# Last output product and router by column halves, a second bank for the value products, and longer stand-in runs

## The diff under test

The value products of head pairs 0 to 4 go to two banks in turn (0, 0, 1, 0, 1) in place of one, and wait for the copy two back; the value product of pair 0 is issued behind the suffix sums of pair 1. In the output product, the last four row blocks for tokens 128 to 255 are computed for columns 0 to 511 first and then for columns 512 to 1023. Each half is added, transposed and copied by itself, into buffers of its own for the second token tile, and the router products are issued as: second tile, first half; first tile; second tile, second half. The sum of squares of the second tile is taken by halves. The stand-in runs change from 2, 8 and 3 to 0, 10 and 5, with 2 more behind the first gather, and the splits of unit U_MOE + 1 move in the order of ScalarE and VectorE.

```diff
--- before.py
+++ after.py
@@ -108,7 +108,7 @@
 FIRST_QUARTERS = (0, 2, 1, 3)
 LIST_BANK = 7
 Z_BANK = [4, 6, 2, 4, 6, 2, 4, 6]
-VALUE_BANK = [0, 0, 0, 0, 0, 2, 4, 6]
+VALUE_BANK = [0, 0, 1, 0, 1, 2, 4, 6]
 
 
 
@@ -158,8 +158,8 @@
         before = sb("before", [P, P])
         ones = sb("ones", [P, P])
         iota = sb("iota", [P, P])
-        rrow = sb("rrow", [P, SEQ])
-        rrow2 = sb("rrow2", [P, SEQ])
+        xT_last = sb("xT_last", [P, 2 * SEQ])
+        rrow, rrow2 = xT_last[:, 0:SEQ], xT_last[:, SEQ:2 * SEQ]
         diag = sb("diag", [P, TT, P])
         onehot_r = sb("onehot_r", [P, TT, P], F32R)
         onehotT = sb("onehotT", [P, TT, P], F32R)
@@ -242,6 +242,7 @@
         act_flat = act_sb[:, :, :].rearrange("p a n -> p (a n)")
         actT_flat_hi = actT_hi[:, :, :].rearrange("p a n -> p (a n)")
         actT_flat_lo = actT_lo[:, :, :].rearrange("p a n -> p (a n)")
+        xT = ((hTf[:, 0, :], hTf[:, 1, :]), (act_flat, xT_last[:, :]))
 
         def two(row):
 
@@ -269,6 +270,7 @@
         ident_done, const_done = sem("ident_done"), sem("const_done")
         vecT_ps, vecT_done = sem("vecT_ps"), sem("vecT_done")
         y0_done, x_ready = sem("y0_done"), sem("x_ready")
+        y1_left = sem("y1_left")
         std_done, rstd_done, rrow_ps, rrow_done = sem("std_done"), sem("rstd_done"), sem("rrow_ps"), sem("rrow_done")
         diag_done = sem("diag_done")
         tr_done = sem("tr_done")
@@ -729,9 +731,7 @@
 
             def x_columns(t):
                 act.wait_ge(tr_done, TR_NORMS - 4 + 2 * t + 2)
-                if t == 1:
-                    act.wait_ge(logits_ps, 1)
-                act.activation(hTf[:, 1, :], ps[:, 2 * t + 1, :], ACT.Copy).then_inc(xT_a, 1)
+                act.activation(xT[t][1], ps[:, 2 * t + 1, :], ACT.Copy).then_inc(xT_a, 1)
 
             def x_high(t):
                 act.wait_ge(rstd_done, 3 + t + 1)
@@ -745,13 +745,18 @@
             square(3, 0, two(hflat_hi[:, 0:D]))
             deviation_of(0)
             x_columns(0)
-            split(U_MOE + 1, halves=(0,))
             x_high(0)
-            split(U_MOE + 1, halves=(1,))
+            act.wait_ge(x_ready, 11)
+            act.activation(hflat_hi[:, 0:512], x[:, 1, 0:512], ACT.Square, accum_out=ssq_c[:, 0, 1:2])
+            act.drain()
+            act.activation(bias_c[:, 1:2], ssq_c[:, 0, 1:2], ACT.Identity, bias=eps_col, scale=1.0 / D)
+            split(U_MOE + 1)
             act.wait_ge(x_ready, 12)
-            square(3, 1, two(hflat_hi[:, 0:D]))
+            act.activation(hflat_hi[:, 512:1024], x[:, 1, 512:1024], ACT.Square, accum_out=ssq_c[:, 1, 1:2])
             x_columns(1)
-            deviation_of(1)
+            act.drain()
+            act.activation(std[:, 3, 1:2], ssq_c[:, 1, 1:2], ACT.Sqrt, bias=bias_c[:, 1:2],
+                           scale=1.0 / D).then_inc(std_done, 1)
             x_high(1)
             act.preload_act_table(ACT.Exp)
             split(U_MOE + 2, halves=(0,))
@@ -1136,9 +1141,7 @@
             def x_columns(t):
 
                 dve.wait_ge(tr_done, TR_NORMS - 4 + 2 * t + 1)
-                if t == 1:
-                    dve.wait_ge(logits_ps, 1)
-                dve.tensor_copy(hTf[:, 0, :], ps[:, 2 * t, :]).then_inc(xT_v, 1)
+                dve.tensor_copy(xT[t][0], ps[:, 2 * t, :]).then_inc(xT_v, 1)
 
             def inverse_of(t):
 
@@ -1154,17 +1157,19 @@
 
             x_columns(0)
             inverse_of(0)
+            dve.wait_ge(y1_left, 1)
+            dve.tensor_tensor(x[:, 1, 0:512], x[:, 1, 0:512], ps[:, 2, :], ALU.add).then_inc(x_ready, 1)
+            x_low(0, 0)
+            x_columns(1)
+            dve.wait_ge(half_used, 2 * (U_WO + 3) + 2)
+            dve.tensor_tensor(x[:, 1, 512:1024], x[:, 1, 512:1024], ps[:, 3, :], ALU.add).then_inc(x_ready, 1)
+            x_low(0, 1)
             split(U_MOE + 1, halves=(0,))
-            x_low(0, 0)
-            x_low(0, 1)
-            add_result(U_MOE - 1, 2, 1)
-            x_columns(1)
-            split(U_MOE + 1, halves=(1,))
             inverse_of(1)
             dve.wait_ge(rstd_done, 5)
             dve.wait_ge(logits_ps, 2)
             for t in range(TT):
-                dve.tensor_scalar(logits[:, t], ps[:, 6, NE * t:NE * (t + 1)], rstd[:, 3, t:t + 1], None, ALU.mult)
+                dve.tensor_scalar(logits[:, t], ps[:, (6, 4)[t], 0:NE], rstd[:, 3, t:t + 1], None, ALU.mult)
             dve.drain()
 
             mine = logits.unsqueeze(3).to_broadcast([P, TT, NE, NE])
@@ -1226,6 +1231,7 @@
             one_hots(0)
             x_low(1, 0)
             x_low(1, 1)
+            split(U_MOE + 1, halves=(1,))
 
             dve.wait_ge(count_ps, 1)
             dve.tensor_scalar(over, ps[:, 6, 0:NE], P + 0.5, None, ALU.is_gt)
@@ -1613,10 +1619,10 @@
             def weighted_values(c):
 
                 pe.wait_ge(p_done, c + 1)
-                if c == 0:
-                    pe.wait_ge(kq_copied, 7)
+                if c in (0, 2):
+                    pe.wait_ge(kq_copied, 7 + c // 2)
                 elif c <= 4:
-                    pe.wait_ge(o_copied, c)
+                    pe.wait_ge(o_copied, (c + 1) // 2 if c < 4 else 3)
                 for b in range(2):
                     for h in range(2):
                         rows = slice(HD * h, HD * (h + 1))
@@ -1650,10 +1656,12 @@
             queries(2, (0,))
             scores(2)
             for r in range(1, KT + 2):
-                if r >= 2:
+                if r > 2:
                     weighted_values(r - 2)
                 if r <= KT:
                     suffix_sums(r - 1)
+                if r == 2:
+                    weighted_values(0)
                 if r == 1:
                     queries(2, (1,))
                 elif r + 1 < KT:
@@ -1671,25 +1679,40 @@
                     out_rows(1, 1, 0)
                     out_rows(1, 0, 1)
                     out_rows(1, 1, 1)
-            k_rows_last([(U_WO + 2, 4, False), (U_WO + 3, 6, False)], late_left, lambda: transposes(3, 0), at=1)
-
-            def logits_of(t):
+            def logits_of(t, kts=range(KT)):
 
                 pe.wait_ge(rw_done, 1)
-                for kt in range(KT):
+                for kt in kts:
                     if kt == 0:
                         pe.wait_ge(xT_v, t + 1)
                     if kt == 4:
                         pe.wait_ge(xT_a, t + 1)
-                    last = pe.matmul(ps[:, 6, NE * t:NE * (t + 1)], hTf[:, kt // 4, P * (kt % 4):P * (kt % 4 + 1)],
+                    last = pe.matmul(ps[:, (6, 4)[t], 0:NE], xT[t][kt // 4][:, P * (kt % 4):P * (kt % 4 + 1)],
                                      rw[:, kt, :], start=(kt == 0), stop=(kt == KT - 1))
-                last.then_inc(logits_ps, 1)
-
+                if kt == KT - 1:
+                    last.then_inc(logits_ps, 1)
+
+            late = [(2 * (U_WO + 2) + n, 4 + n) for n in range(4)]
+            for number, kt in late:
+                last = rows_product(half(number), late_left(kt, 0), (0, 1), False, kt == KT - 1)
+            last.then_inc(y0_done, 1)
+            for number, kt in late:
+                if kt == 5:
+                    transposes(3, 0)
+                last = product(ps[:, 2, :], mix_left(kt, 1), weights(ring(number).start, 512), False, kt == KT - 1)
+            last.then_inc(y1_left, 1)
+            for number, kt in late:
+                if kt == 6:
+                    pe.wait_ge(x_ready, 11)
+                    transpose_quarter(2)
+                product(ps[:, 3, :], mix_left(kt, 1), weights(ring(number).start + 512, 512), False,
+                        kt == KT - 1).then_inc(half_used, 1)
+            logits_of(1, range(4))
+            pe.wait_ge(x_ready, 12)
+            transpose_quarter(3)
             logits_of(0)
-            transposes(3, 1)
-            keep_warm_r(2)
-            logits_of(1)
-            keep_warm_r(8)
+            logits_of(1, range(4, KT))
+            keep_warm_r(10)
 
             pe.wait_ge(sel_done, 1)
             pe.matmul(ps[:, 7, 0:NE], before_r[:, :], sel_r[:, 0], start=True, stop=True)
@@ -1697,7 +1720,7 @@
             pe.matmul(ps[:, 7, NE:2 * NE], before_r[:, :], sel_r[:, 1], start=False, stop=True).then_inc(pos_ps, 1)
             pe.matmul(ps[:, 6, 0:NE], ones_r[:, :], sel_r[:, 0], start=True, stop=False)
             pe.matmul(ps[:, 6, 0:NE], ones_r[:, :], sel_r[:, 1], start=False, stop=True).then_inc(count_ps, 1)
-            keep_warm_r(3)
+            keep_warm_r(5)
 
             def gather_first(b):
 
@@ -1736,6 +1759,7 @@
 
             pe.wait_ge(oneh_done, 1)
             gather_first(0)
+            keep_warm_r(2)
             pe.wait_ge(tbl_done, 1)
             final_item = pe.value_load(table_i[0:1, 4:5], min_val=NE - 1, max_val=MAX_ITEMS - 1)
             gather_first(1)
```

## The computation

```python
def stick_breaking_attention(q, k, v):        # in blocks of 128 queries
    z = jnp.einsum('bqhd,bshd->bhqs', qb, kb) * scale
    log_1m_beta = jnp.where(causal, jax.nn.log_sigmoid(-z), 0.0)
    suffix = lax.cumsum(log_1m_beta, axis=3, reverse=True) - log_1m_beta
    attn = jnp.where(causal, jnp.exp(jax.nn.log_sigmoid(z) + suffix), 0.0)
    outs.append(jnp.einsum('bhqs,bshd->bqhd', attn.astype(vb.dtype), vb))

def moe_swiglu(h, w_router, w_gu, w_down):
    logits = (h @ w_router).astype(jnp.float32)
    top_val, top_idx = lax.top_k(logits, TOP_K)
    top_w = jax.nn.softmax(top_val, axis=-1)
    gates = jnp.sum(jax.nn.one_hot(top_idx, N_EXPERTS) * top_w[..., None], axis=1)
    for e in range(N_EXPERTS):
        y = y + gates[:, e:e + 1] * swiglu(h, w_gu[e], w_down[e])

x = x + o @ b_w_o[j]                          # last output product
h = rms_norm(x, g_ffn[i])
x = x + moe_swiglu(h, ...)
return rms_norm(x, g_final)
```

## Where the time went without the edit

| | before |
|---|---|
| median of 3 runs | 1191.74 us (1191.62 to 1191.80) |
| profiled execution: its time, its span | 1192.38 us, 1190.6 us |
| TensorE (PE) busy | 1173.5 us, 99% of the span |
| TensorE weight loads (PEld) busy | 990.3 us, 83% |
| VectorE (DVE) busy | 964.8 us, 81% |
| ScalarE (ACT) busy | 834.3 us, 70% |
| GpSimd (POOL) busy | 67.7 us, 6% |
| chain that ended last, by engine | PE 97%, DVE 1%, ACT 1%, DMA 1% |
| mean granted TensorE clock | 0.994 |
| DMA | 359.18 MB, 302 GB/s |

### Profiler output for the unedited kernel

How to read it: one execution, slowest core, us unless ns; L and a number is a source line. 1 busy time by engine, 2 the same in 40 slices (tenths; PEclk the granted TensorE clock), 3 DMA queues, 4 the chain that set the end, 5 groups by cost and what they waited for, 6 DMA issues and landing times.

```text
span 1190.6 us, 18832 instructions
## 1 busy us (share of the span) xinstructions
PE 1173.5 (99%) x5898; PEld 990.3 (83%) x5898; DVE 964.8 (81%) x1083; ACT 834.3 (70%) x946; POOL 67.7 (6%) x110
## 2 busy tenths in 40 slices
PE   8999999999998999999999999999999999999997
PEld 8998888887897888888888888888888888888885
DVE  5876655556656679899999999999999999989996
ACT  6445544445656578788788788888878878878885
POOL 1000000000000051000000001001001001000000
PEclk9999999999999989999999999999999999999999
DMA  8672756567440499999999999999999999999980
GB/s 250 200 259 88 231 188 199 176 219 275 152 167 1 138 400 394 388 378 386 389 383 372 389 384 366 389 393 360 389 393 360 393 388 362 394 386 357 395 299 36
DMA packets 185688, 359.18 MB, mean 302 GB/s; under 512 B 12020, under 2 KB 71476, under 8 KB 185652
## 3 DMA queue, kind: packets, MB, share of 16 engines
q1 hardware_dynamic: 182832, 348.99, 80.9%
q0 software_dynamic: 2016, 7.34, 2.3%
q10 hardware_dynamic: 804, 2.39, 0.5%
HBM read 351.86 MB, written 6.82 MB: 301 GB/s over the span
## 4 chain that ended last, share of the span: by engine, by line
PE 97%; DVE 1%; ACT 1%; DMA 1%; issue 0%; ACTq 0%; DVEq 0%; SPq 0%
PE ps L1313 30%; PE ps L1315 30%; PE ps L1314 30%; PE ps L1419 1%; PE ps L1607 1%; PE ps L1390 1%; PE ps L1425 1%; DMA x<-in_x 1%; PE ps L1728 1%; PE ps L1624 0%; PE ps L1710 0%; PE ps L1590 0%; PE ps L1684 0%; PE ps L1597 0%; PE ps L1432 0%
## 5 line engine op out<-in xcount | busy, mean ns | idle before, releaser
L850 DVE TENSOR_TENSOR wlo<-raw,whi 128x1024 fp32r<-128x1024 f32 x658 | 785.2, 1223 | 149.8 <-ACT whi L529 130.8
L529 ACT ACTIVATE whi<-raw 128x1024 fp32r<-128x1024 f32 x657 | 686.6, 1059 | 235.2 <-PE ps L1315 233.4
L1313 PE MATMUL ps<-whi,hT_hi 128*128 128x512 f32 x912 | 361.9, 397 | 0.4 <-DVE hT_lo L882 0.4
L1315 PE MATMUL ps<-whi,hT_lo 128*128 128x512 f32 x912 | 356.4, 391 | 0.0
L1314 PE MATMUL ps<-wlo,hT_hi 128*128 128x512 f32 x912 | 355.9, 390 | 0.0
L1315 PEld LDWEIGHTS ps<-whi,hT_lo 128*128 128x128 f32 x912 | 171.6, 188 | 36.7
L1313 PEld LDWEIGHTS ps<-whi,hT_hi 128*128 128x128 f32 x912 | 171.9, 189 | 34.6 <-DVE hT_lo L882 0.8
L1314 PEld LDWEIGHTS ps<-wlo,hT_hi 128*128 128x128 f32 x912 | 172.1, 189 | 34.1
L1313 PE MATMUL ps<-whi,actT_hi 128*128 128x512 f32 x440 | 172.2, 391 | 0.0
L1315 PE MATMUL ps<-whi,actT_lo 128*128 128x512 f32 x440 | 171.5, 390 | 0.0
L1314 PE MATMUL ps<-wlo,actT_hi 128*128 128x512 f32 x440 | 171.3, 389 | 0.0
(11 more groups left out here) (234 smaller groups left out, 829.9 us busy)
## 6 DMA issues: line engine op xcount, KB each, us to landing
raw<-in_moe_w_gu SPq DMA_DIRECT2D x352, 512.0 KB, 7.8
raw<-in_moe_w_down SPq DMA_DIRECT2D x176, 512.0 KB, 7.9
raw<-in_ffn_w_gu SPq DMA_DIRECT2D x44, 512.0 KB, 4.7
raw<-in_a_w_in SPq DMA_DIRECT2D x24, 512.0 KB, 4.5
raw<-in_ffn_w_down SPq DMA_DIRECT2D x22, 512.0 KB, 3.9
raw<-in_w_kv SPq DMA_DIRECT2D x16, 512.0 KB, 9.1
raw<-in_a_w_out SPq DMA_DIRECT2D x8, 512.0 KB, 9.0
raw<-in_b_w_q SPq DMA_DIRECT2D x8, 512.0 KB, 4.5
```

Source lines behind the costliest of these rows:

```text
L529: act.activation(whi[:, ring(at)], slot(s)[:, h * HALF:(h + 1) * HALF], ACT.Copy).then_inc(hi_done, 1)
L850: dve.tensor_tensor(wlo[:, ring(at)], slot(s)[:, h * HALF:(h + 1) * HALF], whi[:, ring(at)], ALU.subtract).then_inc(lo_done, 1)
L1313: pe.matmul(to, left[0], right[0], start=first, stop=False, skip_group_check=True)
L1315: return pe.matmul(to, left[1], right[0], start=False, stop=last, skip_group_check=True)
```

## Timing with the edit

The kernel needs nearly the same time, 0.50% more.

| | before | after |
|---|---|---|
| median | 1191.80 us (5 runs, 1191.62 to 1192.43) | 1198.20 us (5 runs, 1197.37 to 1198.84) |
| ratio to before, 95% interval | | 1.0050 (1.0039 to 1.0061) |
| profiled execution: its time, its span | 1192.38 us, 1190.6 us | 1198.84 us, 1197.1 us |
| PE busy | 1173.5 us | 1179.5 us |
| DVE busy, ACT busy | 964.8 us, 834.3 us | 964.9 us, 834.9 us |

The change costs 6.4 us. VectorE and ScalarE do the same work, and TensorE has four more matmuls (17 stand-ins in place of 13) and 6.0 us more busy time. Up to 3.4 us of that are matmuls at half the clock, as it was low for 6.9 us more from attention to the first expert's products (the sum over the stretches with the clock under 1.00).

The account below looks back on a forecast made before the run. The prediction took TensorE to bound the kernel. From 1191.74 us it took 1.8 (attention), added 0.4 (router, stand-ins and item count together) and took 3.1 (clock): 1187.2 us, range 1185.8 to 1190.8 us.

Parts of the forecast that it names:

- worst case: Clock falls in the router products, stand-ins run at half speed, gather's fall stays, little of attention's waits won: 1192.8 us.
- Attention: In attention, three TensorE waits, 3.2 us in all, go by new order and second bank; 1.8 us counted on.
- the other two: TensorE waits of 1.22 and 1.06 us in attention for copies out of the single value bank, removed by a second bank.
- Router: At the router matmuls behind the output product, halves let half of them start earlier: about 0.5 us off.
- Stand-ins: Six more stand-in matmuls around router and gathers, 0.23 us each, of which 0.4 us counted as seen.
- Item count: A half split (1.23 us) on VectorE ahead of the item count makes the second gather start 0.5 us later.
- Clock: Behind the first gather, denser stand-ins hold the TensorE clock: 3.4 us to be won, 3.1 us counted on.
- the likeliest case: Stand-ins hold the clock behind the first gather for most of the low stretch: 3.1 us won, hardly better than even.
- 3.4 us are to be won: Behind the first gather, 6.8 us at half speed do 3.4 us of work, won if stand-ins hold the clock.
- this way down: Clock falls during the router products and the ten stand-ins behind them run at half speed: 2.3 us more.

## Looking back

### Why the prediction was wrong

The prediction was 1187.2 us with a range of 1185.8 to 1190.8 us, and a worst case of 1192.8 us; the change measured 1198.2 us beside 1191.8 us. The largest single cause of the outcome is a value product that was given a bank still in use: TensorE waits 3.13 us for it in attention and loses its clock behind that, and the last value product starts 2.7 us later. It is a third of the loss in time: with only the banks and the order of the value products changed the kernel took 1194.55 us beside 1192.32 us. With only the rest changed (output product, router, stand-ins and splits) it took 1194.52 us beside the same. In the trace of that kernel 0.85 us of this arise in a slower start of the launch, 0.3 us up to the first gather, and 0.9 us between the two gathers, where the item count comes later. The last 2.0 us of the 6.4 us are there only when both parts are in. What differs there in the traces is a fall of the clock in the router products. With both parts the row of router products takes 0.8 us more than in the kernel with only the rest changed, the stand-ins 2.0 us more (4.61 in place of 2.58 us), and 0.3 us more follow up to the first gather. Of these 3.1 us, 1.6 us are left at the last matmul. That is argued from the traces, and no run took this fall away without bringing another.

- **Attention: "the second bank takes the other two away ... I count on 1.8 us". This is the step that failed first.** The two waits for copies did go. But the query products already use banks 0 and 1 in turn, and the last of them lies in bank 1 until VectorE has scaled it, behind the softplus of pair 4. The value product of pair 2 was given bank 1 and stood 3.13 us. The wait was to be read in the diff: it asks for the eighth scaled result at pair 2, and in the trace of before that scaling ran at 377.19 us, while the value product of pair 2 had started at 374.81 us. Behind the wait the clock was at 0.50 for about 3.4 us. The last value product came 2.7 us later, where 1.8 us earlier was forecast.
- **The size of what was there to win was right.** With the new order and pair 2 left in bank 0 and only pair 3 in bank 1, and output product, router and stand-ins as before, the last value product came 1.86 us earlier, and the kernel took 1188.95 us beside 1192.32 us, 5.6 us less than with pair 2 in bank 1. The whole change with this choice of bank was not run.
- **Router: "about 0.5 us off" for the halves.** Not so. With the attention part left out, the router products ended 0.95 us sooner behind their start, but the start itself was 1.0 us later, partly because a quarter of the transposes (0.60 us) now stands among the output products. The sum is about zero.
- **Stand-ins: "six more ... I count 0.4 us as seen".** The diff has four more, 17 in place of 13. At full clock they were cheap: with the attention part left out, ten in place of eight behind the router put the first gather 0.25 us later.
- **Item count: 0.5 us later.** Right in kind, and somewhat small. The second gather waited 1.13 us behind two stand-ins (0.46 us) in place of 0.78 us; with the attention part left out it came 0.9 us later behind the first gather than before. With the half split put behind the count in that kernel, the second gather followed the first 1.15 us sooner, and the kernel took 1193.12 us beside 1192.25 us, 0.9 us above before in place of 2.2 us. Not all of this is the split's: the clock fell at another place, a wait of 1.6 us for VectorE came behind, and the trace was already 1.0 us ahead before attention.
- **Clock: "the likeliest case is that they hold it for most of this, 3.1 us". This failed too.** The stand-ins did not hold it. In the profiled execution the clock was at 0.50 for about 13.7 us in three stretches between attention and the experts, where it had been for 6.8 us in one. In the router products it fell at about 423.2 us, and ten stand-ins, put there to keep it up, took 4.61 us and kept TensorE from a result that was ready 2.1 us earlier (VectorE had the selection at 427.2 us, TensorE used it at 429.3 us). With the attention part left out the same ten took 2.58 us. The prediction named this way down and priced it at 2.3 us, near the 2.0 us measured, but as a side case.
- **Clock: "3.4 us are to be won". This term was too large as well.** With pair 3 in place of pair 2 in bank 1, the profiled execution had no fall behind the gather at all. From the second gather's start to the last matmul it was 1.6 us shorter than before, not 3.4 us. Most of the 6.8 us lay in the first expert's products, and there full clock gained only 0.4 us, with a new wait of 1.1 us for VectorE.
- **What the clock gave back.** In the whole change the late fall was shorter, 3.4 us in place of 6.8 us, and the second gather ran at full clock: 1.1 us less up to the first expert's product. The fall in the router products is not needed for that: with only the banks and the order of the value products changed, the late fall was as short, and there was none in the router products. In the whole change with four stand-ins put between the router products and two taken away behind them, the profiled execution had no early fall and the long late one: 1199.62 us beside 1192.25 us, no gain over the whole change.
- **Left open.** Why the fall in the router products comes in some kernels and not in others is not settled. It came with the whole change. Of the two kernels with the attention part left out it came where the half split was moved and not where the split was as in the change. The router products are the same matmuls in all three. Each of these is known from one profiled execution only. About 0.9 us of the profiled difference arises at the start of the launch and was not tried by itself.

### What to carry to other kernels

Before a result is moved to another PSUM bank, list who writes and who still reads that bank at that moment, with times from the trace; a semaphore count in the diff that is met later than the consumer starts today is a wait that can be read off in advance. Stand-in matmuls cost in full wherever the result that they wait for is already there, and nearly twice that if the clock has fallen before them. Price a clock stretch by the place it may move to, as keeping the clock up at one thin stretch can simply move the fall to the next, and by what else sets the pace there: here 6.8 us at half clock were worth 1.6 us, not 3.4 us.

### What the runs showed of the hardware

- The clock can fall while TensorE has no gap. In the whole change TensorE is 2.00 us busy of 2.00 us from 422 to 424 us, with router products of 8 columns, and the clock falls to 0.50 there. With the attention part left out the same row of products went by at 1.00. In attention before, the waits of 1.22 and 1.06 us went by without a fall; the clock fell behind the 3.13 us wait in all three kernels that had it.
- The same instructions can hold the clock in one execution and lose it in another. In two kernels that are alike up to this point, the router products started at 417.29 us and passed at full clock, or at 416.25 us and lost it at about 420.8 us. The Trainium skill ("TensorE: Matmul & The Clock Gate", "What's actually happening") calls the warm-up "run-variable" and lets it depend on the phase at kernel start. The traces show a variation of this kind in the middle of a launch; that it has the same cause no run here shows.
- At the start of the launch the recorded clock is not to be relied on. Both traces have 1.00 from 4 to 8 us, yet eight transposes took 1.09 us there before and 1.97 us after, and 1.97 us is also what eight took before in a stretch recorded at 0.51. The Trainium skill warns, on the same page under "Seeing it yourself", that clock records on trn2 have been seen to be unreliable; with these numbers this case agrees. All five kernels with the new router had the slow transposes, and the three without it the fast ones; whether that is more than chance was not tried. The slow transposes do not by themselves bring the later start of attention: with the half split moved they were slow too (1.97 us), and the first scores started at 347.59 us, 0.16 us earlier than before.

The clock recorded at the start, before and then after (4 to 6 and 8 to 10 us):

```profile
4.00:6.00 2.00, 1.31 (x9) 0.98 (x9) 0.17 (x1) 0.08 (x1) 1.63 (x8) 1.00 1.03 319
...
8.00:10.00 2.00, 1.65 (x8) 1.65 (x9) 1.95 (x3) 2.00 (x8) 0.00 (x0) 0.51 1.11 352
```

```profile
4.00:6.00 2.00, 1.48 (x8) 1.15 (x8) 0.17 (x1) 0.08 (x1) 1.63 (x8) 1.00 1.03 344
...
8.00:10.00 2.00, 1.76 (x8) 1.76 (x9) 2.00 (x4) 2.00 (x8) 0.00 (x0) 1.00 1.10 351
```
